# Two gate jobs moved from retention to the last delta pair, and rounding, waits and small products reordered at the norms, the up and the down stages

## The diff under test

- One unit (two gate jobs) leaves retention for the last delta pair, which now has four jobs like the others; its value taps, their transposes and scaling go to the places they have in the first three pairs.
- In retention's last couple of heads the first unit of the merge product (`first_merge`) stands where the two jobs stood. The merge uses other PSUM banks, and the first half's copies go bank by bank.
- At each norm ScalarE rounds the third unit ahead of the square root.
- In the two gated up stages TensorE waits for the copies out of PSUM (`up_set`), not for the product (`up_ev`). In the last down stage ScalarE rounds unit 3 before, not after, the last high part.
- In the attention projections (`mid1`) the narrow index product goes ahead of the unit before which it was last, its turning and the rounding of the scaled rows come earlier, and half of unit 6 is loaded, rounded and split ahead.

The diff, cut to its core:

```diff
@@ -96,7 +96,7 @@
     counts = [("up0", 22), ("dn0", 22), ("mid1", 10), ("merge1", 12), ("wout", 8), ("up1", 22), ("dn1", 22),
-              ("ret", 13), ("merge2a", 4), ("dn", 23), ("merge2b", 4), ("wo", 8), ("up2", 22), ("dn2", 22)]
+              ("ret", 12), ("merge2a", 4), ("dn", 24), ("merge2b", 4), ("wo", 8), ("up2", 22), ("dn2", 22)]
     U = {}
@@ -377,6 +377,7 @@
             act.activation(sq[:, k % 2, :], xT[:, k, :], ACT.Square).then_inc(sq_ready, 1)
+        rounds(act, u + 2, 1)
         act.activation(stat[:, 63:64], eps_c[:, :], ACT.Sqrt)
@@ -475,14 +478,14 @@
         step(1, 4)
-        pe.wait_ge(up_ev, b0 + 1)
+        out = up_set if f < 2 else up_ev
+        pe.wait_ge(out, b0 + 1)
         step(2, 0)
 ...
             for i, bank in ((2 * pair + 1, 4), (2 * pair + 2, 0)):
-                pe.wait_ge(up_ev, b0 + i - 1)
+                pe.wait_ge(out, b0 + i - 1)
                 step(i, bank)
-    gate_set, up_set = sem("gate_set"), sem("up_set")
@@ -513,7 +516,7 @@
-        rounds(act, u0 + 2, 2)
+        rounds(act, u0 + 3, 1)
         evac(0, 0)
@@ -621,8 +624,7 @@
             else:
-                before(lambda: round_unit(act, u0 + 2, 0, u0 // 2 + 1, 1024))
-                round_unit(act, u0 + 3, 1, u0 // 2 + 1, 1024)
+                before(lambda: rnd(1))
         else:
@@ -886,6 +889,12 @@
                 panel(sp, u1 + 5, A['w_q_idx'][0], 0, 2, 0)
+                parts = panel_parts(w, 0, 0, c0)
+                for dst, src in parts[2:4]:
+                    sp.dma_start(dst, src).then_inc(k_in, 16)
+                load(sp, u, 0, parts[0:2])
+                panel(sp, u + 1, w, 4, 4, c0)
+                continue
             if u == u1:
@@ -907,7 +916,10 @@
         los(pool, u1 + 4, 2, 1024)
-        los(pool, u1 + 6, 4)
+        pool.wait_ge(k_hi, 1)
+        pool.tensor_tensor(wl[:, 0, EH], raw[:, 0, EH], wh[:, 0, EH].bitcast(F32), ALU.subtract).then_inc(k_lo, 1)
+        los(pool, u1 + 6, 1, 1024)
+        los(pool, u1 + 7, 3)
         pool.wait_ge(*by_act("qb"))
@@ -961,6 +973,7 @@
             pe.wait_ge(kd_set, 1)
+            pe.wait_ge(wi_ev, 1)
             for k in range(2):
@@ -973,18 +986,19 @@
         unit_T(pe, u1 + 2, 0, 4, 0, 4, h_hi, h_lo, True, False)
-        unit_T(pe, u1 + 3, 1, 4, 4, 4, h_hi, h_lo, False, True, asides={9: turn_cq, 12: turn_kd})
         pe.wait_ge(wi_lo, 1)
-        pe.wait_ge(*by_act("kT"))
+        pe.wait_ge(*by_act("pn"))
         narrow_product(wi_h, wi_l, PS[0:8, 3, :]).then_inc(wi_mm, 1)
+        unit_T(pe, u1 + 3, 1, 4, 4, 4, h_hi, h_lo, False, True, asides={1: turn_wi, 3: turn_cq, 6: turn_kd})
 ...
         pe.wait_ge(cq_s, 1)
-        unit_N(pe, u1 + 4, 4, 0, 2, cq_hi, cq_lo, True, True, asides={3: turn_wi})
-        pe.wait_ge(wi_ev, 1)
+        unit_N(pe, u1 + 4, 4, 0, 2, cq_hi, cq_lo, True, True)
+        pe.wait_ge(*by_act("kT"))
         unit_N(pe, u1 + 5, 0, 0, 2, cq_hi, cq_lo, True, True)
 ...
         pe.wait_ge(*by_act("qa_sq"))
+        pe.wait_ge(k_lo, 1)
         unit_T(pe, u1 + 6, 0, 4, 0, 4, h_hi, h_lo, True, False, (h_ready, H_DONE[1] + KD))
@@ -1292,7 +1306,7 @@
         act.dma_start(wuv[:, :, :], A['w_uv_a'][0].rearrange("h c d -> c h d")).then_inc(wuv_in, 16)
-        rounds(act, u1 + 2, 2)
+        rounds(act, u1 + 3, 1)
         act.wait_ge(w_used, u1 + 2)
@@ -1302,6 +1316,8 @@
         rounds(act, u1 + 4, 1, 1024)
+        act.wait_ge(wi_mm, 1)
+        act.activation(wiT, PS[0:8, 3, :], ACT.Copy).then_inc(m1_act, 1)
         act.wait_ge(cq_T, 1)
@@ -1309,20 +1325,20 @@
         act.activation(kiT[:, :], PS[:, 3, :], ACT.Copy).then_inc(m1_act, 1)
+        rounds(act, u1 + 5, 1, 1024)
+        for k in range(4):
+            scaled_high(act, 1, k, u1)
         act.wait_ge(w_used, u1 + 4)
         act.activation(qbT[:, :, :], PS[:, 4:8, :], ACT.Copy, scale=PER ** -0.5).then_inc(m1_act, 1)
-        rounds(act, u1 + 5, 1, 1024)
-        act.wait_ge(wi_mm, 1)
-        act.activation(wiT, PS[0:8, 3, :], ACT.Copy).then_inc(m1_act, 1)
-        for k in range(4):
+        act.wait_ge(k_in, 32)
+        act.activation(wh[:, 0, EH], raw[:, 0, EH], ACT.Copy).then_inc(k_hi, 1)
+        for k in range(4, KD):
             scaled_high(act, 1, k, u1)
-        rounds(act, u1 + 6, 1)
+        rounds(act, u1 + 6, 1, 1024)
 ...
         act.activation(qn[:, :, :], PS[:, 4:8, :], ACT.Copy).then_inc(m1_act, 1)
-        for k in range(4, KD):
-            scaled_high(act, 1, k, u1)
         rounds(act, u1 + 7, 1)
@@ -1359,14 +1375,14 @@
         ins.then_inc(kd_set, 1)
+        dve.wait_ge(wi_T, 1)
+        dve.scalar_tensor_tensor(widx[:, :, :], PS[:, 2, 0:32].rearrange("p (t h) -> p t h", t=NT), 8 ** -0.5 * 64 ** -0.5,
+                                 rcol.unsqueeze(2).to_broadcast([P, NT, 8]), ALU.mult, ALU.mult).then_inc(wi_ev, 1)
         dve.wait_ge(*by_act("cq_hi"))
 ...
         ins.then_inc(cq_s, 1)
-        dve.wait_ge(wi_T, 1)
-        dve.scalar_tensor_tensor(widx[:, :, :], PS[:, 2, 0:32].rearrange("p (t h) -> p t h", t=NT), 8 ** -0.5 * 64 ** -0.5,
-                                 rcol.unsqueeze(2).to_broadcast([P, NT, 8]), ALU.mult, ALU.mult).then_inc(wi_ev, 1)
         scaled_dve(dve, 1, G_MIX, 0, 4)
@@ -1568,7 +1584,7 @@
         pool.memset(small[:, 240:241], 0.0).then_inc(lv_set, 1)
-        los(pool, U["merge2a"], 4)
+        los(pool, U["merge2a"] + 1, 3)
@@ -1620,16 +1636,18 @@
             pe.wait_ge(rg_ev, b - 1)
-            wide_mm(pe, b, 6, 0, 5)
+            if p < 3:
+                wide_mm(pe, b, 6, 0, 5)
+            else:
+                first_merge(pe, ua, 0, 2)
             ret_turn(pe, odd)
-            wide_mm(pe, b, 6, 5, KD)
             if p < 3:
+                wide_mm(pe, b, 6, 5, KD)
                 pe.wait_ge(r_y, odd + 1)
 ...
                 ret_scores(pe, p + 1)
-        pe.wait_ge(rg_ev, KD)
-        wide_mm(pe, 9, 7, 0, KD)
+        first_merge(pe, ua, 2, 4)
@@ -1712,11 +1730,7 @@
                 ret_gate_silu(act, even + 2)
-            else:
-                wide_out(act, 8, 6)
             ret_hi(act, odd)
-        wide_out(act, 9, 7)
-        rounds(act, U["merge2a"] + 1, 1)
@@ -1845,28 +1859,45 @@
             panel(sp, ua + 2 * n + 1, A['w_ret_br_2'][0], 4, 4, 512 * n)
-            if n:
-                wide_store(sp, 4)
+
+    MERGE_BANKS = ((2, 5, 6, 7), (4, 5, 6, 7))
+
+    def first_merge(pe, u, k0, k1):
+
+        n, lead = (u - ua) // 2, 4 * ((u - ua) % 2)
+        if k0 == 0:
+            pe.wait_ge(w_lo, u + 1)
+        for k in range(k0, k1):
+            for m, bank in enumerate(MERGE_BANKS[n]):
+                if u == ua and k == 0 and bank == 7:
+                    pe.wait_ge(rg_ev, KD)
+                if u == ua + 2 and k == 0 and m:
+                    pe.wait_ge(M1_copied, m)
+                c0 = k * 512 + m * P
+                ins = mm3(PS[:, bank, :], wh[:, u % 2, c0:c0 + P], wl[:, u % 2, c0:c0 + P], yr_hi[:, lead + k, :],
+                          yr_lo[:, lead + k, :], lead + k == 0, lead + k == KD - 1)
+        if k1 == 4:
+            ins.then_inc(w_used, 1)
 ...
         pe.wait_ge(r_lo, 8)
-        for n in range(2):
-            if n:
-                pe.wait_ge(fl_ev, GATES + 2)
-            unit_T(pe, ua + 2 * n, (ua + 2 * n) % 2, 4 * n, 0, 4, yr_hi, yr_lo, True, False)
-            unit_T(pe, ua + 2 * n + 1, (ua + 2 * n + 1) % 2, 4 * n, 4, 4, yr_hi, yr_lo, False, True)
+        for u in (ua + 1, ua + 2, ua + 3):
+            first_merge(pe, u, 0, 4)
     def merge2a_act(act):
-        for n in range(2):
-            rounds(act, ua + 2 + 2 * n, 2)
-            act.wait_ge(w_used, ua + 2 * n + 2)
-            act.activation(M1[:, 4 * n:4 * n + 4, :], PS[:, 4 * n:4 * n + 4, :], ACT.Copy).then_inc(M1_copied, 1)
+        rounds(act, ua + 2, 1)
+        act.wait_ge(w_used, ua + 2)
+        for m, bank in ((1, 5), (2, 6), (3, 7), (0, 2)):
+            act.activation(M1[:, m, :], PS[:, bank, :], ACT.Copy).then_inc(M1_copied, 1)
+        rounds(act, ua + 3, 3)
+        act.wait_ge(w_used, ua + 4)
+        act.activation(M1[:, 4:8, :], PS[:, 4:8, :], ACT.Copy).then_inc(M1_copied, 1)
 ...
             panel(sp, ub + v, A['w_dn_br_2'][0], 4 * (v % 2), 4, 512 * (v // 2))
-            if v == 2:
-                wide_store(sp, WIDE - 1)
+            if v in (1, 2):
+                wide_store(sp, WIDE - 3 + v)
@@ -1916,7 +1947,7 @@
     def merge2b_dve(dve):
-        dve.wait_ge(M1_copied, 2)
+        dve.wait_ge(M1_copied, 5)
         for n in range(2):
@@ -2014,8 +2045,7 @@
             wide_load(sp, IN_RET + 2 * pp)
-            if pp < 3:
-                wide_load(sp, IN_RET + 2 * pp + 1)
+            wide_load(sp, IN_RET + 2 * pp + 1)
@@ -2030,10 +2060,10 @@
             else:
-                pe.wait_ge(M1_copied, 1)
+                pe.wait_ge(M1_copied, 4)
                 unit_T(pe, u, u % 2, 0, 0, 4, h_hi, h_lo, True, False)
                 unit_T(pe, u + 1, (u + 1) % 2, 0, 4, 4, h_hi, h_lo, False, True)
```

(77 more changed lines are left out.)

## The computation

```python
def swiglu(h, w_gate, w_up, w_down):
    return (jax.nn.silu(h @ w_gate) * (h @ w_up)) @ w_down

# first block
x = x + 0.5 * swiglu(rms_norm(x, g_ffn1), w1_gate, w1_up, w1_down)
proj = rms_norm(x, g_mix) @ w_in     # split into c_q, k_a, v_a, k_idx, w_idx, q_b, k_b, v_b, gates
merged = sigmoid(gate_a) * (y_a @ w_o_a) + sigmoid(gate_b) * (y_b @ w_o_b)
x = x + merged @ w_out
x = x + 0.5 * swiglu(rms_norm(x, g_ffn2), w2_gate, w2_up, w2_down)

# second block
proj = rmsnorm(h, g_mix) @ w_in      # split into rq .. rgate, dq .. dz, db, da, gate_r, gate_d
y_ret = (silu(rgate) * ro) @ w_ret_br            # ro: retention, normed by head
y_dn = (do * silu(dz)) @ w_dn_br                 # do: delta rule, normed by head
merged = sigmoid(gate_r) * y_ret + sigmoid(gate_d) * y_dn
h = h + merged @ w_o
up = causal_dwconv(rmsnorm(h, g_ffn) @ w_up, ffn_conv_w) + ffn_conv_b
a, b = split(up)
h = h + (silu(a) * b) @ w_down
return rmsnorm(h, g_final)
```

## Where the time went without the edit

| what | value |
|---|---|
| time, median of 3 runs | 2349.42 us (2346.34 to 2349.8) |
| profiled execution: its own time, span | 2343.36 us, 2341.6 us |
| TensorE matmul busy | 2264.3 us (97%), 12106 matmuls |
| mean granted TensorE clock | 0.991 |
| VectorE (DVE), ScalarE (ACT), GpSimd (POOL) busy | 1064.6, 799.7, 939.4 us |
| TensorE waits for GpSimd just behind the norms of up0, mid1, up1, retention, up2 | 2.0, 2.8, 2.0, 3.2, 2.0 us |
| TensorE waits for GpSimd from 2150 us to the end (last down stage) | 3.6 us |
| starts of successive 512-column matmuls at full clock | 0.23 us apart |

### Profiler output for the unedited kernel

How to read it: one execution, slowest core, us unless ns; L and a number is a source line. 1 busy time by engine, 2 the same in 40 slices (tenths; PEclk the granted TensorE clock), 3 DMA queues, 4 the chain that set the end, 5 groups by cost and what they waited for, 6 DMA issues and landing times.

```text
span 2341.6 us, 30096 instructions
## 1 busy us (share of the span) xinstructions
PE 2264.3 (97%) x12106; PEld 1815.5 (78%) x12106; DVE 1064.6 (45%) x1512; ACT 799.7 (34%) x814; POOL 939.4 (40%) x509
## 2 busy tenths in 40 slices
PE   7999999899999999999999999999999999999997
PEld 5888788676656778887877888888887777888786
DVE  5423202476753343231064531646556445888602
ACT  4222213437644332222143542332424144232212
POOL 3555443343412435544444253323233143445343
PEclk9999999999999999999999999999999899999999
DMA  4223223343322323223232122212122233232122
GB/s 147 90 90 107 81 90 98 77 73 59 71 101 94 101 93 94 90 89 99 94 96 90 55 81 90 91 54 74 54 73 77 70 106 99 91 107 90 63 99 72
DMA packets 162137, 203.36 MB, mean 87 GB/s; under 512 B 12204, under 2 KB 116983, under 8 KB 162039
## 3 DMA queue, kind: packets, MB, share of 16 engines
q1 hardware_dynamic: 155264, 197.16, 28.0%
q10 hardware_dynamic: 6775, 4.80, 0.7%
HBM read 191.45 MB, written 10.49 MB: 86 GB/s over the span
## 4 chain that ended last, share of the span: by engine, by line
PE 84%; DVE 6%; issue 4%; ACT 4%; POOL 2%; DMA 0%; ACTq 0%; SPq 0%; DVEq 0%; POOLq 0%
PE PS L212 23%; PE PS L214 22%; PE PS L213 22%; POOL wl L203 2%; PE PS L243 2%; PE PS L245 2%; PE PS L244 2%; DVE cv L2288 1%; PE PS L2093 1%; PE PS L1106 1%; PE PS L2108 1%; PE PS L2111 1%; PE PS L1640 1%; PE PS L1203 1%; ACT wh L192 1%
## 5 line engine op out<-in xcount | busy, mean ns | idle before, releaser
L203 POOL TENSOR_TENSOR wl<-raw,wh 128x1024 fp32r<-128x1024 f32 x336 | 862.9, 2584 | 1291.8 <-ACT wh L192 1291.8
L212 PE MATMUL PS<-h_hi,wh 128*128 128x512 f32 x1696 | 678.6, 400 | 18.4 <-POOL wl L203 9.7
L214 PE MATMUL PS<-h_hi,wl 128*128 128x512 f32 x1696 | 662.6, 391 | 0.0
L213 PE MATMUL PS<-h_lo,wh 128*128 128x512 f32 x1696 | 661.7, 390 | 0.0
L192 ACT ACTIVATE wh<-raw 128x2048 fp32r<-128x2048 f32 (+1 forms) x214 | 333.3, 1558 | 883.3 <-PE PS L214 835.0
L212 PEld LDWEIGHTS PS<-h_hi,wh 128*128 128x128 f32 x1696 | 319.3, 188 | 104.7 <-issue 33.8
L214 PEld LDWEIGHTS PS<-h_hi,wl 128*128 128x128 f32 x1696 | 318.9, 188 | 68.0
L213 PEld LDWEIGHTS PS<-h_lo,wh 128*128 128x128 f32 x1696 | 319.6, 188 | 61.4 <-issue 0.7
L212 PE MATMUL PS<-act_hi,wh 128*128 (+1 forms) x528 | 210.2, 398 | 7.5 <-DVE work L549 3.9
L677 DVE SCALAR_TENSOR_TENSOR xT<-PS,xT 128x512 f32<-128x512 f32 x40 | 27.4, 686 | 403.1 <-PE PS L214 402.9
L213 PE MATMUL PS<-act_lo,wh 128*128 (+1 forms) x528 | 209.6, 397 | 0.0
(11 more groups left out here) (446 smaller groups left out, 2881.0 us busy)
## 6 DMA issues: line engine op xcount, KB each, us to landing
raw<-in_w_in_dram SPq DMA_DIRECT2D x96, 512.0 KB, 4.7
raw<-in_w_up_dram SPq DMA_DIRECT2D x82, 512.0 KB, 4.8
raw<-in_w_down_dram SPq DMA_DIRECT2D x132, 256.0 KB, 2.8
raw<-in_w_gate_dram SPq DMA_DIRECT2D x42, 512.0 KB, 3.9
raw<-in_w_in_dram SPq DMA_DIRECT2D x16, 256.0 KB, 3.7
raw<-in_w_out_dram SPq DMA_DIRECT2D x16, 256.0 KB, 2.8
raw<-in_w_ret_br_dram SPq DMA_DIRECT2D x8, 512.0 KB, 4.6
gates<-stage SPq DMA_DIRECT2D x16, 256.0 KB, 5.6
```

Source lines behind the costliest of these rows:

```text
L203: ins = nc.gpsimd.tensor_tensor(wl[:, slot, part], raw[:, slot, part], wh[:, slot, part].bitcast(F32), ALU.subtract)
L212: nc.tensor.matmul(dst, sh, mh, start=start, stop=False)
L213: nc.tensor.matmul(dst, sh, ml, start=False, stop=False)
L214: return nc.tensor.matmul(dst, sl, mh, start=False, stop=stop)
```

## Measured

Change in run time: -1.4%.

The changed kernel takes 2315.03 us (median of 4 runs, 2314.16 to 2316.53) against 2347.88 us before: ratio 0.9863, 95% interval 0.9847 to 0.988. The profiled execution's span fell from 2341.6 to 2312.5 us, by 29.1 us; the profile of the kernel before is of one of its faster executions (2343.36 us), so the two profiles differ by less than the medians do.

A forecast was written before the change was run, and what follows sets the result against it. TensorE was taken to bound the kernel, busy 2264.3 of 2341.6 us, so only waits and lost clock could be won: 15.6 + 3.9 + 10.5 + 2 - 2 = 30 us, giving 2319.5 us, range 2311 to 2331.

The forecast's parts named there:

- Late weight slices: Waits for GpSimd's weight slices, 12.0 us behind five norms, 3.6 us in last down stage, end by earlier rounding: 15.6 us.
- The ends of the two gated stages: Both gated feed-forward stages end on a wait for the DVE product; waiting for the PSUM copy suffices: 3.9 us won.
- The last delta pair: Last delta pair waits 6.1 us for DVE, then clock 0.61; two gate jobs as cover return 10.5 us.
- The attention projections: TensorE waits 3.4 us there for the query copy; earlier index and rounding work should return about 2 us.
- Two us taken off for the merge product: 2 us lost to bank-by-bank waits of the second merge half and less cover for the last head's low part.

## Afterwards

### Why the prediction was right, and where it erred

The forecast was 30 us less (2319.5 us, range 2311 to 2331); 32.9 us less was measured. The main cause is that ScalarE rounds the third weight unit ahead of each norm's square root, no longer behind it: with that alone put back the kernel went from 0.9863 to 0.9963 of the time before, 1.00 of the 1.37 points won, and in the trace its stretches grew by 20.7 us, where the whole change had won 29.1 us. Put back alone, the two gate jobs cost 0.63 points and the ends of the gated stages 0.19, and the projections gained 0.20; with intervals of about 0.2 points to either side these are no exact shares. The steps one by one:

- Late weight slices, counted as 15.6 us: TensorE waited for GpSimd's low parts, 12.0 us behind the norms and 3.6 us in the last down stage, because ScalarE rounded late. The mechanism was right and the term too small. TensorE's waits for GpSimd fell from 16.9 to 1.8 us; with the norms' rounding put back 12 us of wait returned, but the stretches grew by 20.7 us, mostly since the granted clock fell behind four of the five waits (0.79 over 8 us, three times). How much the clock adds differs between executions: in the profile of the kernel before it fell behind two of the five. The new order in the last down stage was not put back alone; with it kept and the norms' rounding put back, that stage's wait of 3.6 us stayed away, and from norm 5 to the end the kernel took 371.7 us, not 375.3.
- The ends of the two gated stages, counted as 3.9 us. Right for the wait, too small by the clock: with TensorE waiting for the product again, not for the copy out of PSUM, 3.9 us of wait and 6.0 us of stretch came back.
- The last delta pair, counted as 5.4 us of wait and 5.1 us of clock. The wait went as forecast, and in the profiles before and after the levels fell from 30.3 to 25.1 us. But the 5.1 us are one execution's: with the two jobs back in retention the same wait of 6.1 us was followed by levels of 26.9 us, 1.8 us longer than the changed kernel's. That the clock, and not VectorE's value taps between the levels, made them long is shown by the kernel before with 24 idle matmuls in the wait: taps in place, clock 1.00, 26.1 us. That kernel was no faster in time, though, so what this step is worth in time stays open between the 4.9 us of one profile and the 0.63% of the medians.
- The attention projections, "about 2 us" won. This step was wrong in sign. The prediction took the index product's earlier place and the earlier rounding for a gain without following ScalarE's queue. TensorE waits 8.8 us there for the scaled copy of the query q_b. With the first four scaled rows moved ahead of unit 5's rounding, and nothing else, the wait was 3.0 us, and from the second norm to the third the kernel took 422.6 us, not 428.8; with the whole part in its old order it took 425.5 us.
- Two us taken off for the merge product that took the jobs' place in retention: nothing of it showed. With the two jobs gone, the kernel is shorter by 10.7 us from norm 4 to the first delta pair's levels, the length of the moved work.

That the sum came out near was in part luck. By the two profiles the stretch with the projections ended 7.7 us worse than counted (2.9 us longer, where 2.8 us at its norm and 2 us behind it should have gone), and the others together 6.7 us better: 2.1 us in each of the two gated feed-forward stretches, 1.1 us in the last, 0.8 us from norm 4 to 5 with the 2 us taken off for the merge among them, and 0.6 us ahead of the first norm. Most of the 2.1 us is clock behind a short wait (in the kernel before 0.83 over 268 to 278 us, 0.66 over 843 to 848 us), which the prediction counted in the last pair only.

The 3.4 us wait that the projections had before, which the prediction put down to the query copy, ended with something else. The profile names no releaser for it; in the timeline of the kernel before GpSimd's low part of the next weight unit ends 0.1 us ahead of TensorE's matmul, and the query copy 1.4 us ahead:

```profile
458.44 4.72 POOL L203 TENSOR_TENSOR wl<-raw,wh 128x1024 fp32r<-128x1024 f32 x2 [10.28 <-ACT wh L192]
...
460.03 1.86 ACT L1323 ACTIVATE qn<-PS 128x2048 f32<-128x2048 f32 x1
...
463.27 0.47 PE L212 MATMUL PS<-h_hi,wh 128*128 128x512 f32 x1 [3.35 <-issue]
```

By these rows it was one more late weight slice. The change rounds and splits half of that unit ahead, and the wait is gone; whether that half alone does it was not tested.

The chain that makes the 8.8 us stands in the changed kernel's timeline (ScalarE and the waiting matmul):

```profile
437.84 1.06 ACT L192 ACTIVATE wh<-raw 128x1024 fp32r<-128x1024 f32 x1 [5.12 <-PE PS L214]
438.80 1.13 ACT L391 ACTIVATE h_hi<-norm 128x512 fp32r<-128x512 f32 x2
...
442.69 0.63 ACT L391 ACTIVATE h_hi<-norm 128x512 fp32r<-128x512 f32 x1 [2.75 <-DVE norm L421]
444.08 0.63 ACT L391 ACTIVATE h_hi<-norm 128x512 fp32r<-128x512 f32 x1 [0.76 <-DVE norm L421]
444.62 1.86 ACT L1332 ACTIVATE qbT<-PS 128x2048 f32<-128x2048 f32 x1
...
446.53 0.79 PE L243 MATMUL PS<-wh,cq_hi 128*128 128x512 f32 x1 [8.78 <-ACT qbT L1332]
```

ScalarE is idle for 5.12 us until TensorE ends weight unit 3 of the projections, which frees the slot that unit 5 is rounded into; the four scaled rows (L391), which needed no such wait, stand behind that, and the copy behind them. Before the change the copy came first, and the index product, which the change moved ahead of unit 3, covered it.

What a short wait costs beyond itself is seen in the kernel before at the end of the first gated stage (timeline, TensorE):

```profile
266.59 0.40 PE L214 MATMUL PS<-act_hi,wl 128*128 128x512 f32 x1
268.94 0.50 PE L212 MATMUL PS<-act_hi,wh 128*128 128x512 f32 x1 [1.95 <-DVE work L549]
...
270.51 0.63 PE L212 MATMUL PS<-act_hi,wh 128*128 128x512 f32 x1
270.94 0.63 PE L213 MATMUL PS<-act_lo,wh 128*128 128x512 f32 x1
...
274.08 0.39 PE L212 MATMUL PS<-act_hi,wh 128*128 128x512 f32 x1
274.31 0.40 PE L213 MATMUL PS<-act_lo,wh 128*128 128x512 f32 x1
```

Some 1.6 us behind the end of the idle 1.95 us eight matmuls start 0.43 us apart, then 0.23 us again: the granted clock had gone to the lower of its two levels, 1.2 GHz instead of 2.4 GHz. The Trainium skill ("TensorE: Matmul & The Clock Gate", Part 1: The HAM clock gate) says that activity releases the throttle on the engine's clock, and names 1.2 GHz and 2.4 GHz as its two states; the spacings agree.

### What to carry to other kernels

Where TensorE is 97% busy, look at what stands ahead of the semaphore that ends each of its waits: an engine that is idle a few microseconds earlier may be able to do the same work then, as ScalarE did here. Count a wait of TensorE as its length plus what the clock may lose behind it, as a range, since it differs from execution to execution. And when work is moved forward in an engine's queue, write down what each instruction there waits for: one that waits long blocks all that stands behind it.

### What the runs showed of the hardware that was not expected

One VectorE product in each delta pair, with both inputs in SBUF, takes 1.21 or 3.41 us, and which of them goes with a few hundredths of a microsecond in the start of GpSimd's subtraction beside it. In the last pair of the changed kernel (timeline):

```profile
1800.19 1.21 DVE L2388 TENSOR_TENSOR work<-work,seen 128x1024 f32<-128x1024 f32 x1
1800.20 5.77 POOL L203 TENSOR_TENSOR wl<-raw,wh 128x1024 fp32r<-128x1024 f32 x2 [1.88 <-ACT wh L192]
```

and in that of the kernel in which ScalarE rounds the four scaled rows ahead of unit 5 (no change to the delta rule):

```profile
1797.01 5.66 POOL L203 TENSOR_TENSOR wl<-raw,wh 128x1024 fp32r<-128x1024 f32 x2 [1.84 <-ACT wh L192]
1797.04 3.41 DVE L2388 TENSOR_TENSOR work<-work,seen 128x1024 f32<-128x1024 f32 x1
```

In the eight profiles this product was long four times, and each time GpSimd had started 0.02 to 0.03 us ahead of it; where GpSimd started at most 0.01 us ahead, or later, it took 1.21 us. So a lead of 0.03 us of GpSimd goes with 2.2 us more on VectorE, and TensorE then waits 2.05 us. Where VectorE wasn't held up, the GpSimd instruction was the slower one: 3.44 us in the first of these two pairs, 2.35 us in the second. In three of the four cases TensorE's clock fell behind its wait. Levels of a pair with the stall, first without loss of clock (the kernel with the four rows ahead of unit 5), then with it (the kernel with the norms' rounding put back), and below them that kernel's next pair, without the stall:

```profile
1685.40:1712.60 27.20, 25.12 (x518) 20.57 (x518) 14.53 (x34) 2.99 (x3) 5.66 (x3) 1.00 0.32 99
...
1492.80:1524.50 31.70, 29.62 (x518) 24.12 (x518) 14.54 (x34) 3.02 (x3) 5.67 (x3) 0.84 0.28 85
1607.10:1632.20 25.10, 25.10 (x518) 20.56 (x518) 12.30 (x33) 3.03 (x3) 5.78 (x2) 1.00 0.36 107
```

So a difference of 0.03 us in a start goes with 2.1 us in the first of these pairs and with 6.6 us in the second; the stall stood in three of the eight profiles. The Trainium skill ("SBUF — State Buffer", Who interferes with whom) says that a VectorE instruction with two SBUF inputs contends with a GpSimd instruction that reads SBUF, and that the order of issue decides who blocks; these rows agree.
